# A bias table written to DRAM by broadcast transfers straight from on-chip memory, instead of through a one-row copy in DRAM

## The chip, the cores and the metric

One core of a Trainium2 chip. The metric is the device time of one execution in microseconds (us). TensorE (PE) does matmuls and transposes, VectorE (DVE), ScalarE (ACT) and GpSimd (POOL) do the elementwise work, SyncE (SP) issues most of the transfers. Each engine works through its own instructions in order and waits on semaphores. SBUF is the on-chip memory of 128 partitions, PSUM holds matmul results.

## The reference, cut to what matters

One layer of an encoder for 512 prompt positions and 64 sample positions (576 rows of 1024): norm, one input projection, two attention mixers, gated merge, feed-forward, a small extra embedding. The part that the change touches is the learned bias of mixer A, a number per head and clipped distance:

```python
rel = jnp.clip(q_pos[:, :, None] - k_pos[:, None, :], -REL_CLIP, REL_CLIP) + REL_CLIP
bias = jnp.moveaxis(rel_table.astype(jnp.float32)[:, rel], 0, 1)
s = jnp.where(band_mask(q_pos, k_pos)[None, :, None], s + bias[None], MASK_VALUE)
```

REL_CLIP is 128 and there are 8 heads. As the bias depends on the distance alone, the table of a head for 128 queries is one row of 384 numbers, shifted by one for each query.

## The kernel before, in words

Everything is kept transposed: 8 blocks of 128 features by 576 positions. Every matrix product is `project` (line 1354): the weights come in pieces of 128 x 512 numbers (256 KB), through a ring of four slots. A piece goes SP (transfer into `w_raw`, line 353), ACT (`w_hi`, line 632), POOL (`w_lo`, line 465), and PE then does three matmuls for each pair of high and low parts. SP may refill a slot once POOL is done with the piece in it. Pieces are counted through the whole kernel: 0 to 5 are those of the first attention unit (v, k and q of two A heads), 6 to 11 those of the second, and so on. There are twelve units, 4 of mixer A (two heads each) and 8 of mixer B. The projections of unit u+1 are spread between the attention steps of unit u.

At the start PE turns the input into the transposed layout (line 1393), and works at the v and k projections of unit 0 at the same time (`two_tasks`: 8 steps of 12 matmuls, each step as soon as its block of the input is split by ACT, line 668, and DVE, line 975). The q projection of unit 0, which uses pieces 4 and 5, is a plain `project` behind it, with 48 matmuls.

The bias table of mixer A is made at the start too:

- SP loads the 8 head rows into `band_sb` (8 partitions; line 366), and DVE fills the first 128 of the 384 numbers of each row by a copy (line 969), which sets `band_made`.
- SP waits for `band_made`, stores `band_sb` as 8 rows in DRAM (`band_row`, 12 KB; line 392), waits until it has landed (`row_kept`), and issues four transfers from DRAM to DRAM (line 395), one for each unit u. Each repeats the 768 numbers of two heads 128 times: `band_bias[u]`, 384 KB. Each has a semaphore of its own, `band_kept[u]`.
- POOL waits for `band_kept[u]` and loads the shifted window of 256 numbers for each of 128 queries into `tab_a` (`load_table`, line 473), for units 0 and 1 at the start, for 2 and 3 later. `finish_table` (lines 479, 482) fills in the rest of the table.

The order of all this is written out by hand. On POOL, what stands behind the two `load_table` of the start are the low parts of pieces 4 and 5, then `finish_table(0)`, then the low parts of pieces 6 to 9. On SP, pieces 6 and 7 stand behind the four table transfers. ACT does the high parts of pieces 6 to 9 behind its share of the input (lines 668 to 674).

Of the kernel before, what the change touches and what calls it, by code (L numbers as in the profile page):

```python
# [26 lines left out]
F32, F32R, I32 = mybir.dt.float32, mybir.dt.float32r, mybir.dt.int32  # L27
ALU, ACT, AX = mybir.AluOpType, mybir.ActivationFunctionType, mybir.AxisListType

P = 128  # L30
# [85 lines left out]
def encoder_layer(nc, x_prompt, x_sample, cache_a_k, cache_a_v, cache_b_k, cache_b_v, p_prompt, p_sample,  # L116
# [10 lines left out]
    NA = AW // P  # L127
# [4 lines left out]
    REL = rel_bias_reversed.shape[2] // 2  # L132
# [10 lines left out]


    BW = P + 2 * REL
    band_row = nc.dram_tensor("band_row", [2 * NA, BW], F32, kind="Internal").ap()
    band = nc.dram_tensor("band_bias", [NA, P, 2, BW], F32, kind="Internal").ap()

# [29 lines left out]
    with ExitStack() as ctx:  # L180
        def sb(name, shape, dt=F32, stack=ctx):
            return stack.enter_context(nc.sbuf_tensor(name, shape, dt))

        def sem(name):
            return ctx.enter_context(nc.semaphore(name))
# [14 lines left out]
        with ExitStack() as start:  # L200
# [8 lines left out]
            band_sb = sb("band_sb", [2 * NA, BW], F32, start)  # L209
# [52 lines left out]
        def x_bank(j):  # L262

            return (score, turn_out, proj[0], proj[1])[j if j < X_EARLY else j % 2]
# [12 lines left out]
        x_loaded = [sem(f"x_loaded{t}") for t in range(QB)]  # L277
        rows_loaded, lam_loaded, rel_loaded = sem("rows_loaded"), sem("lam_loaded"), sem("rel_loaded")
        band_made = sem("band_made")
        row_kept, band_kept = sem("row_kept"), [sem(f"band_kept{u}") for u in range(NA)]  # L280
        consts, dist_made = sem("consts"), sem("dist_made")
        vec = sem("vec")
        pool_own = sem("pool_own")
# [63 lines left out]
        def _(sp):  # L347
# [41 lines left out]
            sp.dma_start(lam_in[:, :, :], bass.AP(diff_lambda.tensor, 0, [[0, P], [64, 4], [1, 64]])  # L389
                         ).then_inc(lam_loaded, 16)  # L390
            sp.wait_ge(band_made, 1)
            sp.dma_start(band_row[:, :], band_sb[:, :]).then_inc(row_kept, 16)
            sp.wait_ge(row_kept, 16)
            for u in range(NA):
                sp.dma_start(band[u], bass.AP(band_row.tensor, 2 * u * BW, [[0, P], [BW, 2], [1, BW]])
                             ).then_inc(band_kept[u], 16)
            with sp.Fori(0, (NA - 2) // 2) as it:
                for v in range(2):
                    unit_pieces(0, Count(1 + v, [(it, 2)]), a_cols)
# [61 lines left out]
        def _(pool):  # L461
# [5 lines left out]

            def load_table(u):


                src = bass.AP(band.tensor, u * P * 2 * BW + P, [[2 * BW - 1, P], [BW, 2], [1, 2 * REL]])
                pool.wait_ge(band_kept[u], 16)
                pool.dma_start(tab_a[u % 2][:, :, TW - 2 * REL:TW], src).then_inc(tab_loaded[u % 2], 16)

            def finish_table(u):
# [26 lines left out]
            for p in range(2, RING):  # L502
# [5 lines left out]
            pool.dma_start(cv[:, :].rearrange("p (j n) -> p j n", n=P),  # L508
                           cav[:, 0:P].rearrange("(j p) n -> p j n", p=P)).then_inc(cv_loaded, 16)
            for u in range(2):  # L510
                load_table(u)

            for n in range(2):
# [40 lines left out]
            for u in range(NA):  # L554
                if u >= 1 and u + 1 < NA:

                    finish_table(u + 1)
                unit(Count(u), "A", "A" if u + 1 < NA else "B", u % 2, "A" if u else None)
                if u + 2 < NA:
                    pool.wait_ge(biased, JOBS * (u + 1))  # L560
                    load_table(u + 2)
# [359 lines left out]
        def _(dve):  # L921
# [33 lines left out]
            def mean_x(t):  # L955
                n = rows(t)
                dve.wait_ge(x_squared, t + 1)
                dve.tensor_scalar(sq_x[0:n, t:t + 1], ss_x[0:n, t:t + 1], 1.0 / D, EPS, ALU.mult, ALU.add
                                  ).then_inc(x_mean, 1)

            def keep_x(j):

                dve.wait_ge(x_turned, j + 1)
                dve.tensor_copy(hT[:, j], x_bank(j)[:, 0:T]).then_inc(x_kept[0], 1)

            for t in range(QB - 1):
                mean_x(t)
            dve.wait_ge(rel_loaded, 16)
            dve.tensor_copy(band_sb[:, 0:P], band_sb[:, P:P + 1].broadcast_to([2 * NA, P])).then_inc(band_made, 1)

            for k in range(KB):
                if k % 2 == 0 and k + 2 < KB:
                    keep_x(k + 2)
                dve.wait_ge(g_hi, k + 1)
                dve.scalar_tensor_tensor(out=act_lo[:, k], in0=hT[:, k] if k else x_bank(0)[:, 0:T], scalar=gcol[:, G_PRE + k:G_PRE + k + 1],
                                         in1=act_hi[:, k].bitcast(F32), op0=ALU.mult, op1=ALU.subtract
                                             ).then_inc(g_split, 1)
                if k == 0:
                    keep_x(0)
                if k == RING:  # L980
                    mean_x(QB - 1)

# [707 lines left out]
```

## Time and profile before

| | |
|---|---|
| time, median of 3 runs | 1173.67 us (1173.4 to 1174.47) |
| the profiled execution's own time | 1173.4 us |
| its span | 1171.8 us |
| PE busy | 97% of the span |
| DVE, ACT, POOL busy | 41%, 36%, 43% |
| share of the chain that ended last | PE 91%, DVE 6% |

The span is what the profiler saw; the execution's time is 1.6 us longer. "L354" would be line 354 of the kernel. Of two times in front of a row, the first is the start since the span's start, the second the length, in us. A transfer's row shows only its issue by a queue; when it lands is told in the transfer views. The core has 16 DMA engines, and the share of a queue is the time of its packets over 16 engines' time.

### The profile page before, as it was taken

How to read it: one execution, taken by the hardware profiler on the slowest of the kernel's cores; microseconds unless marked ns; L12 is line 12 of the kernel's file. 1: busy time of each engine (PE TensorE's matmuls, PEld its weight loads, DVE VectorE, ACT ScalarE, POOL GpSimd, SP SyncE). 2: the span in 40 equal slices, each digit the busy share in tenths (PEclk: the TensorE clock that was granted, in tenths of full speed). 3: DMA queues.
4: the chain of work that ended last, by engine and by line, in shares of the span. 5: the costliest groups of instructions: out<-in, count | busy, mean ns of one | idle time of the engine just before them, and what ended most of it. 6: DMA issues, size and time to landing. Idle time of an engine off the chain costs nothing.

```text
span 1171.8 us, 22786 instructions
## 1 busy us (share of the span) xinstructions
PE 1141.7 (97%) x8318; PEld 1085.8 (93%) x8318; DVE 482.7 (41%) x908; ACT 426.5 (36%) x905; POOL 504.0 (43%) x420
## 2 busy tenths in 40 slices
PE   6999999999999999999999899999999999999897
PEld 5888988888888889999999899999999999999897
DVE  3433344555554662112442367214313511442655
ACT  6344444444445444232223353212222221233352
POOL 4533334344543533333445554544434443444641
PEclk9999999999999999999999999999999999999899
DMA  7322222223223222232222212322222222222122
GB/s 218 110 85 90 79 84 70 69 84 93 84 77 88 84 84 64 81 101 81 81 81 82 62 55 74 106 81 81 81 82 86 82 81 81 81 81 86 48 73 81
DMA packets 165097, 98.78 MB, mean 84 GB/s; under 512 B 6393, under 2 KB 160242, under 8 KB 165042
## 3 DMA queue, kind: packets, MB, share of 16 engines
q1 hardware_dynamic: 160114, 83.62, 24.6%
q0 software_dynamic: 4928, 14.42, 3.7%
q8 instruction: 35, 0.57, 0.2%
q14 instruction: 20, 0.16, 0.0%
HBM read 88.57 MB, written 11.02 MB: 85 GB/s over the span
## 4 chain that ended last, share of the span: by engine, by line
PE 91%; DVE 6%; ACT 1%; issue 1%; DMA 1%; SPq 0%; DVEq 0%; ACTq 0%
PE proj L1354 75%; PE turn_out L1516 3%; PE score L1434 3%; PE turn_out L1495 2%; PE turn_out L1511 1%; DVE wide L1220 1%; PE turn_out L1466 1%; PE score L1441 1%; DVE hT L1249 1%; ACT prob L684 1%; DMA x_tm<-x_sample 1%; DVE prob L1043 1%; PE score L1382 1%; PE turn_out L1528 1%; DVE act_lo L1238 1%
## 5 line engine op out<-in xcount | busy, mean ns | idle before, releaser
L465 POOL TENSOR_TENSOR w_lo<-w_raw,w_hi 128x512 fp32r<-128x512 f32 x292 | 394.2, 1353 | 585.8 <-ACT w_hi L632 585.4
L1354 PE MATMUL proj<-act_hi,w_hi 128*128 128x288 f32 x1600 | 362.4, 308 | 8.6 <-DVE act_lo L1238 3.5
L1354 PE MATMUL proj<-act_lo,w_hi 128*128 128x288 f32 x1600 | 344.1, 297 | 0.0
L1354 PE MATMUL proj<-act_hi,w_lo 128*128 128x288 f32 x1600 | 343.4, 296 | 0.0
L632 ACT ACTIVATE w_hi<-w_raw 128x512 fp32r<-128x512 f32 x292 | 182.2, 627 | 378.8 <-PE proj L1354 377.8
L1354 PEld LDWEIGHTS proj<-act_hi,w_hi 128*128 128x128 f32 x1600 | 255.2, 190 | 29.2 <-issue 16.6
L1354 PEld LDWEIGHTS proj<-act_hi,w_lo 128*128 128x128 f32 x1600 | 258.8, 190 | 0.0
L1354 PEld LDWEIGHTS proj<-act_lo,w_hi 128*128 128x128 f32 x1600 | 258.7, 190 | 0.0
L1354 PE MATMUL proj<-mid_hi,w_lo 128*128 128x288 f32 x640 | 137.3, 295 | 0.0
L1354 PE MATMUL proj<-mid_hi,w_hi 128*128 128x288 f32 x640 | 137.3, 295 | 0.0
L1354 PE MATMUL proj<-mid_lo,w_hi 128*128 128x288 f32 x640 | 137.2, 295 | 0.0
L1354 PEld LDWEIGHTS proj<-mid_hi,w_hi 128*128 128x128 f32 x640 | 102.5, 188 | 0.2 <-DVE mid_lo L1277 0.2
L1354 PEld LDWEIGHTS proj<-mid_lo,w_hi 128*128 128x128 f32 x640 | 102.6, 188 | 0.0
L1354 PEld LDWEIGHTS proj<-mid_hi,w_lo 128*128 128x128 f32 x640 | 102.5, 188 | 0.0
L684 ACT ACTIVATE prob<-prob,neg_max 128x128 f32<-128x128 f32 (+4 forms) x108 | 62.6, 580 | 100.8 <-DVE neg_max L1043 100.8
L1296 DVE TENSOR_TENSOR wide<-proj,wide 128x576 f32 x24 | 18.2, 758 | 124.1 <-PE proj L1354 124.1
L708 ACT ACTIVATE probT<-turn_out 128x512 f32<-128x512 f32 (+3 forms) x88 | 37.9, 430 | 46.4 <-PE turn_out L1495 35.8
L1274 DVE SCALAR_TENSOR_TENSOR up_a<-up_t 128x576 f32<-128x576 f32 x32 | 52.3, 1633 | 1.1
L837 ACT ACTIVATE mid_hi<-up_a 128x576 f32 (+1 forms) x32 | 22.0, 687 | 69.9 <-DVE up_a L1274 69.9
L1043 DVE CUSTOM_DVE_ANT_0 prob<-score,tab_b 128x128 f32<-128x128 f32 (+4 forms) x80 | 41.1, 541 | 14.1 <-PE score L1434 10.8
L1516 PE MATMUL turn_out<-v_tm,probT 128*128 128x64 f32 (+1 forms) x320 | 45.1, 280 | 0.1
L1516 PEld LDWEIGHTS turn_out<-v_tm,probT 128*128 128x128 f32 x320 | 39.8, 191 | 5.4 <-ACT probT L708 4.1
(203 smaller groups left out, 1082.9 us busy)
## 6 DMA issues: line engine op xcount, KB each, us to landing
w_raw<-w_in SPq DMA_DIRECT2D x72, 256.0 KB, 2.9
w_raw<-w_up SPq DMA_DIRECT2D x64, 256.0 KB, 2.8
w_raw<-w_down SPq DMA_DIRECT2D x64, 256.0 KB, 2.8
w_raw<-w_gate SPq DMA_DIRECT2D x32, 256.0 KB, 2.7
w_raw<-w_branch_b SPq DMA_DIRECT2D x16, 256.0 KB, 2.9
w_raw<-w_out SPq DMA_DIRECT2D x16, 256.0 KB, 2.8
w_raw<-w_ple_gate SPq DMA_DIRECT2D x16, 256.0 KB, 2.8
out<-k_tm POOLq DMA_DIRECT2D x12, 256.0 KB, 3.7
```

Of the source, the lines that this page charges most:

```text
L465: pool.tensor_tensor(w_lo[:, slot], w_raw[:, slot], w_hi[:, slot].bitcast(F32), ALU.subtract).then_inc(lo_done, 1)
L632: act.activation(w_hi[:, slot], w_raw[:, slot], ACT.Copy).then_inc(hi_done, 1)
L684: act.activation(prob[b][m][0:np_, 0:n], prob[b][m][0:np_, 0:n], ACT.Exp, scale=-1.0, bias=neg_max[0:np_, b, m:m + 1], accum_out=sums[0:np ...
L708: act.activation(probT[m][0:np_, 0:n], turn[0:np_, 0:n], ACT.Copy).then_inc(turn_free, 1)
L837: act.activation(block_of(mid_hi, n), up_a[:, :], ACT.Copy).then_inc(up_hi, 1)
L1043: last = dve.tensor_tensor_reduce(prob[b][m][rs, 0:n], score[rs, 512 * m:512 * m + n], tab, -1.0, 3e38, ALU.add, ALU.min, neg_max[rs, b, m ...
L1274: dve.scalar_tensor_tensor(out=up_a[:, :], in0=up_t[:, :], scalar=0.0, in1=up_t[:, :], op0=ALU.max, op1=ALU.mult).then_inc(up_ready, 1)
L1296: dve.tensor_tensor(halves(d), acc[b], halves(d), ALU.add).then_inc(proj_free[b], 1)
L1354: last = pe.matmul(out[:, h], w[:, slot, at], x[:, k, HALF * h:HALF * h + HALF], start=(k == 0 and s == 0), stop=(k == blocks - 1 and s == 2))
L1434: pe.matmul(score[:, 512 * m:512 * m + n], qT[par][h, P * i:P * i + P], kT[par][h, 0:n], start=True, stop=True).then_inc(scored, 1)
L1495: last = pe.transpose(turn[:, P * j:P * j + P], prob[i % 2][0 if i == QB - 1 else m][:, P * j:P * j + P], ident[:, :])
L1516: last = pe.matmul(outp[:, c], probT[m][:, P * j:P * j + P], v_tm[:, j, c], start=(j == 0), stop=(j == i))
```

## The change

`band_row` and its wait go. The four table transfers take the row from `band_sb` in SBUF itself, two partitions each, repeated 128 times by a step of zero. `band_bias` is laid out by head, then query, not by query, then head. The four semaphores become two, one for the first transfer and one for the other three together, and POOL waits for all three of the latter ahead of loading the table of unit 1. The DVE copy into `band_sb` moves from ahead of the first input block to behind the third (k == 2).

```diff
-    band_row = nc.dram_tensor("band_row", [2 * NA, BW], F32, kind="Internal").ap()
-    band = nc.dram_tensor("band_bias", [NA, P, 2, BW], F32, kind="Internal").ap()
+    band = nc.dram_tensor("band_bias", [2 * NA, P, BW], F32, kind="Internal").ap()
...
-        row_kept, band_kept = sem("row_kept"), [sem(f"band_kept{u}") for u in range(NA)]
+        band_kept = [sem("band_kept_first"), sem("band_kept_others")]
...
             sp.wait_ge(band_made, 1)
-            sp.dma_start(band_row[:, :], band_sb[:, :]).then_inc(row_kept, 16)
-            sp.wait_ge(row_kept, 16)
             for u in range(NA):
-                sp.dma_start(band[u], bass.AP(band_row.tensor, 2 * u * BW, [[0, P], [BW, 2], [1, BW]])
-                             ).then_inc(band_kept[u], 16)
+                sp.dma_start(band[2 * u:2 * u + 2], band_sb[2 * u:2 * u + 2].unsqueeze(1).broadcast_to([2, P, BW])
+                             ).then_inc(band_kept[min(u, 1)], 16)
...
             def load_table(u):
-
-                src = bass.AP(band.tensor, u * P * 2 * BW + P, [[2 * BW - 1, P], [BW, 2], [1, 2 * REL]])
-                pool.wait_ge(band_kept[u], 16)
+                src = bass.AP(band.tensor, 2 * u * P * BW + P, [[BW - 1, P], [P * BW, 2], [1, 2 * REL]])
                 pool.dma_start(tab_a[u % 2][:, :, TW - 2 * REL:TW], src).then_inc(tab_loaded[u % 2], 16)
...
             for u in range(2):
+                pool.wait_ge(band_kept[u], (1, NA - 1)[u] * 16)
                 load_table(u)
...
             for t in range(QB - 1):
                 mean_x(t)
-            dve.wait_ge(rel_loaded, 16)
-            dve.tensor_copy(band_sb[:, 0:P], band_sb[:, P:P + 1].broadcast_to([2 * NA, P])).then_inc(band_made, 1)
...
                 if k == 0:
                     keep_x(0)
+                if k == 2:
+
+                    dve.wait_ge(rel_loaded, 16)
+                    dve.tensor_copy(band_sb[:, 0:P], band_sb[:, P:P + 1].broadcast_to([2 * NA, P])
+                                    ).then_inc(band_made, 1)
```

The program's own rows for SP around the table transfers, first before. Behind the names of the tiles stand the sizes of the destination's access pattern.

```order
12 L353 DMA w_raw<-w_in 128x4x128 [waits lo_done] x2
13 L389 DMA lam_in<-diff_lambda 128x256
14 L392 DMA band_row<-band_sb 8x384 [waits band_made]
15 L395 DMA band_bias<-band_row 128x768 [waits row_kept]
16 L395 DMA band_bias<-band_row 128x768 x3
```

And of the changed kernel:

```order
12 L352 DMA w_raw<-w_in 128x4x128 [waits lo_done] x2
13 L388 DMA lam_in<-diff_lambda 128x256
14 L392 DMA band_bias<-band_sb 256x1x384 [waits band_made]
15 L392 DMA band_bias<-band_sb 256x1x384 x3
```

One transfer and one wait are gone; the four others now write 256 rows of 384 numbers rather than 128 rows of 768. Their source pattern, which these rows don't show, is 2 partitions by 128 repeats by 384 numbers; before it was 128 repeats by 768 numbers.

POOL at the start, before:

```order
15 L506 DMA ck<-cache_a_k 128x4x128
16 L508 DMA cv<-cache_a_v 128x4x128
17 L473 DMA tab_a<-band_bias 128x2x256 [waits band_kept0]
18 L473 DMA tab_a<-band_bias 128x2x256 [waits band_kept1]
19 L465 TENSOR_TENSOR w_lo<-w_raw,w_hi 128x512 [waits hi_done] x2
20 L479 COPY tab_a<-tab_a 128x2x384 [waits tab_loaded0]
```

And of the changed kernel:

```order
15 L501 DMA ck<-cache_a_k 128x4x128
16 L503 DMA cv<-cache_a_v 128x4x128
17 L468 DMA tab_a<-band_bias 128x2x256 [waits band_kept_first]
18 L468 DMA tab_a<-band_bias 128x2x256 [waits band_kept_others]
19 L462 TENSOR_TENSOR w_lo<-w_raw,w_hi 128x512 [waits hi_done] x2
20 L474 COPY tab_a<-tab_a 128x2x384 [waits tab_loaded0]
```

The order is the same, only the second wait is now for transfers 2 to 4 together; the two low parts in row 19 are those of pieces 4 and 5.

## Rows read from the trace of the kernel before

**Rows 1.** The page: busy times, the hardware queue, the chain by engine.
```profile
PE 1141.7 (97%) x8318; PEld 1085.8 (93%) x8318; DVE 482.7 (41%) x908; ACT 426.5 (36%) x905; POOL 504.0 (43%) x420
...
q1 hardware_dynamic: 160114, 83.62, 24.6%
...
PE 91%; DVE 6%; ACT 1%; issue 1%; DMA 1%; SPq 0%; DVEq 0%; ACTq 0%
```

**Rows 2.** The chain that ended last, 0 to 60 us: start, length, work.
```profile
12.03 0.36 PE score L1393
...
12.50 0.12 PE proj L1393
12.64 0.76 DVE hT L964
13.40 0.74 DVE act_lo L975
...
14.38 3.22 PE proj L1354 x12
...
18.75 2.13 PE proj L1354 x12
...
23.96 1.78 PE proj L1354 x12
...
31.39 2.61 PE proj L1354 x18
34.09 0.77 DVE vT L998
34.91 6.66 PE proj L1354 x48
```

**Rows 3.** POOL in order of time, 9 to 90 us.
```profile
26.63 0.95 POOL L506 DMA_DIRECT2D ck<-cache_a_k  x1
27.58 0.77 POOL L508 DMA_DIRECT2D cv<-cache_a_v  x1
28.32 1.43 POOL L473 DMA_DIRECT2D tab_a<-band_bias  x2
29.76 2.53 POOL L465 TENSOR_TENSOR w_lo<-w_raw,w_hi 128x512 fp32r<-128x512 f32 x2
```

**Rows 4.** SP in order of time, 9 to 90 us.
```profile
16.59 0.33 SPq L392 DMA_DIRECT2D band_row<-band_sb  x1
18.99 2.47 SPq L395 DMA_DIRECT2D band_bias<-band_row  x4
21.58 63.98 SPq L353 DMA_DIRECT2D w_raw<-w_in  x15
```

**Rows 5.** DVE in order of time, 9 to 90 us.
```profile
11.76 0.85 DVE L969 COPY band_sb<-band_sb 8x128 f32<-8x128 f32 x1 [1.19 <-DMA band_sb<-rel_bias]
...
19.47 1.54 DVE L975 SCALAR_TENSOR_TENSOR act_lo<-hT,gcol,act_hi 128x576 fp32r<-128x576 f32 x2
24.00 0.76 DVE L964 COPY hT<-score 128x576 f32<-128x576 f32 x1 [2.99 <-PE score L1393]
```

**Rows 6.** Transfers, 20.2 to 20.8 us: the packets, the share of 16 engines.
```profile
DMA packets 29, 0.09 MB, mean 148 GB/s; under 512 B 0, under 2 KB 0, under 8 KB 29
...
q1 hardware_dynamic: 29, 0.09, 36.8%
```

**Rows 7.** Transfers, 21.6 to 25 us: the same.
```profile
DMA packets 312, 0.85 MB, mean 251 GB/s; under 512 B 34, under 2 KB 34, under 8 KB 312
...
q1 hardware_dynamic: 312, 0.85, 96.6%
```

**Rows 8.** Transfers issued in 19 to 30 us: count, size, median us to landing.
```profile
band_bias<-band_row SPq DMA_DIRECT2D x4, 384.0 KB, 5.5
...
tab_a<-band_bias POOLq DMA_DIRECT2D x2, 256.0 KB, 4.6
ck<-cache_a_k POOLq DMA_DIRECT2D x1, 256.0 KB, 4.7
cv<-cache_a_v POOLq DMA_DIRECT2D x1, 256.0 KB, 4.6
```

## The prediction, as made before the changed kernel was run

> **What bounds the kernel now.** I read the page first: PE is busy 97% of the span and holds 91% of the chain that ended last [rows 1]. So time is gained only where PE waits, and whatever makes PE wait in one place is added whole, as no later stage has idle time in which to make it good. What the change touches lies in the first 45 us, so I went on to the chain of waits there [rows 2], and to the timelines of POOL, SP and DVE beside it [rows 3 to 5]. In the chain the reader is to see that neither the table nor a wait for it appears. The work that starts at 34.91 is the q projection of unit 0 (48 matmuls). It was released by DVE freeing its accumulator (34.09 + 0.77), not by its weights: their low parts (pieces 4 and 5) were made by POOL from 29.76 on, 2.53 for two, so the first was there at 31.03, 3.9 us early [rows 3]. That 3.9 us is the cover of everything that stands ahead of it on POOL.
>
> **The parts of the change.**
>
> *The copy on DVE moves.* It took 0.85 at 11.76 and was over at 12.61 [rows 5]. Next in line was the copy of an input block, started at 12.64 because PE's transposes ended at 12.62 (12.50 + 0.12) [rows 2]. So taking it out there gains 0 to 0.1 us. In its new place it stands between the two operations of the row at 19.47; DVE then has 2.99 us idle ahead of 24.00 [rows 5], and PE's fourth step, which needs the second of them, starts at 23.96 [rows 2] while the second would end at 21.01 + 0.85 = 21.9. Cost 0, cover 2.1 us. The copy would be over, and band_made set, between 20.4 and 21.1 instead of 12.6. SP was at that wait at 16.59, so SP now stands there about 4 us.
>
> *The DRAM row and its wait go.* SP lost 16.59 to 18.99 with them, 2.4 us [rows 4]. The four table transfers were issued from 18.99; now they can be from about 20.7 (20.4 to 21.2). On SP the table is 1.7 us later than before, not earlier. Behind them on SP are pieces 6 and 7, before at 21.58, now at about 23.2. Neither wait that goes was in the chain: gain 0.
>
> *The four transfers change their source.* This is the term that decides. The bytes are the same, 4 x 384 KB. Before, each had 128 as the outermost count on both sides, and they ran on all engines: 96.6% of 16 at 251 GB/s [rows 7], which is 1.6 us each. Now the source's outermost count is 2 (two partitions, each repeated 128 times), and the destination is 256 rows of 1.5 KB. No row shows a transfer of that shape, so I bound it from both sides. If it is still dealt out over 16 engines, it costs what it did: 1.6 us each, 6.3 in all. If it is dealt out by the outermost count that both sides share, 2 engines do it all, each 128 packets of 1.5 KB in each transfer, 512 packets in all. One engine's pace: 36.8% of 16 x 0.6 us over 29 packets of 3 KB is 122 ns a packet where the engines are little loaded [rows 6], 25 GB/s; 96.6% of 16 x 3.4 over 312 is 168 ns where they are full, 18 GB/s [rows 7]; and over all of the queue's 512-byte packets 24.6% of 16 x 1171.8 over 160114 is 28.8 ns, 18 GB/s [rows 1]. A packet of 1.5 KB is then 61 to 84 ns, and I take 65, near the little loaded end (14 engines are idle) with a little more for the smaller packet. 512 x 65 ns = 33.3 us; the ends are 31.2 and 43. I take the two engines, since the outermost count is the one thing in the pattern that changed by more than a layout, and since a step of zero inside it leaves two distinct rows to deal out.
>
> The Trainium skill bears on this: "DMA: Bandwidth & Descriptors", section "Why a DMA increments its semaphore by 16 and not by 1", says that the number of engines is the largest up to 16 that divides the slowest dimension of both access patterns. By that rule it is 2 here, and it speaks against this change; no run shown so far has such a transfer.
>
> *What waits for it.* Packets began about 1.4 us behind the first issue, as before (18.99 to 20.4, the start of the transfers in the stretch of rows 6; an estimate). So 20.7 + 1.4 = 22.1 to 55.4. In this time POOL's own loads ck, cv and the first table (256 KB each [rows 8]) put 16 KB each on the same two engines, at 18 GB/s 0.9 us each: 58.1. All four are then in. POOL has come to its wait for band_kept_others at about 31 (the first transfer lands at 22.1 + 8.3, and then the first tab_a load is issued), and stays there till 58.1. Behind it on POOL stand the load of the second table (1.43 / 2 = 0.7) and the low part of piece 4 (2.53 / 2 = 1.27) [rows 3]: 60.1, and PE starts at 60.2 in the place of 34.91. That is 25.3 us.
>
> *What else is late.* Pieces 6 and 7 are on all 16 engines, two of which are busy with the table; they land some 2 us behind it, at about 60 to 61, and PE wants them only after the 48 matmuls, 6.7 us on. Piece 8 goes out when the low part of piece 4 is made, as before. The table of unit 0 has landed long ago. The second one has 35 us. None adds anything.
>
> *PE starts anew.* After its idle time at the start, the first 12 matmuls took 3.22 us from 14.38 and the next group of 12 took 2.13 from 18.75, against 1.78 at 23.96 [rows 2], with the granted clock at full all that time. After 25 us of idling I expect the same: 1.4 + 0.35, and a quarter us for what stands there in the place of transposes: 2.0 us. Bounds 0 and 3.
>
> **The sum,** against the profiled execution's own 1173.4 us (the median shown is 1173.67, 0.3 above): 25.3 + 2.0 - 0.05 = 27.3, so 1200.7; I say 1201. With 61 ns, no sharing and no slow start it is 33.3 - 31.2 + 2.7 + 2.0 = 6.8 less, 1194; with 84 ns and 3 for the start it is 9.7 + 1 more, 1211.
>
> **The rivals.**
>
> *Not slower: the transfers are spread over 16 engines.* Then they run from 22.1 for 6.3 us and all four are in by about 29.4 (before: the median was 5.5 from issue to landing [rows 8], and the last issue ended at 21.46; everything is 1.7 later). POOL comes to its second wait at about 29.0 [rows 3], waits up to 0.5 us, and the cover of 3.9 us takes it. The result is 1173.4 plus or minus 0.2. The place is the source pattern of SP's four transfers; it decides from 8 engines on (1024 packets / 8 x 84 ns = 10.8, in by 32.9, plus 0.7 and 1.27 for POOL: just in time for 34.91; 4 engines would cost 6 to 11 us). For it: the destination has 256 rows. Against it: the rows of the source cannot be shared out without cutting the repeated dimension. Chance 0.16.
>
> *Much slower: the two engines hinder each other.* Both read next-door partitions. If they only take turns, all 1024 packets stand in a row: 1024 x 65 = 66.6, 33 us more, 1234; a half-way case gives 1218. For it: nothing in the profile has two engines on two partitions. Against it: every weight transfer has 16 engines on 128 partitions without such a loss. Chance 0.18.
>
> "SBUF — State Buffer" of the Trainium skill, section "Door 1: The DMA port swizzle", puts partitions 0 to 3 behind one port, which carries 27.6 GB/s as it was measured. By that figure 1.57 MB take an estimated 57 us and the time would be 1225; no row here shows it.
>
> *Faster.* The one true gain on PE's path is the 0.1 us at 12.64. To be 2.3 us (0.2%) faster, a wait in the first 35 us would have to be due to the table, and the chain has none. Chance 0.02.
>
> **How the numbers follow.** The two-engine case has 0.62 (1194 to 1211), the hindered one 0.18 (to 1236), the spread one 0.16, something between (5 to 15 us slower, from an uneven dealing) 0.02, faster 0.02. The predicted time is that of the likeliest, 1201. The range holds the first two cases, 0.80: 1193 to 1236. What this measurement can tell from no change is about 0.2%, 2.3 us: faster 0.02, same 0.15, slower 0.83.
>
> **What would show it.** In the chain of waits of the changed kernel, a piece of POOL and of a transfer of the table should stand between about 35 and 60 us. POOL should stand idle ahead of its second tab_a load, released by a transfer of band_bias. The four transfers should have landing times that climb by some 8 us each, to about 35, and in 31 to 55 us the mean share of the 16 engines should be near 2/16 = 0.125 with about 45 GB/s. Pieces 6 and 7 should show landing times of over 30 us. From 60 us on, all stages should have their old lengths. The forecast is wrong if the share in that stretch is high and short (then the spread case), if the landing times climb by 13 to 17 us (the hindered one), or if PE starts the q projection before 40 us.

## The result, and the profile after

The changed kernel takes 1224.99 us (median of 4 runs, 1224.72 to 1225.34) against 1173.54 for the kernel before (4 runs): a ratio of 1.0445, 95% interval 1.043 to 1.0459. It is 51.5 us slower, 24 more than the 27 us that I forecast; the time lies between my likeliest case (1201) and its hindered rival (1234). It is inside the stated range of 1193 to 1236 only because that range took in the rival; the likeliest case by itself ended at 1211.

The page of the changed kernel, the lines that answer to [rows 1]:

```profile
PE 1141.7 (93%) x8318; PEld 1085.9 (89%) x8318; DVE 480.1 (39%) x908; ACT 426.8 (35%) x905; POOL 503.5 (41%) x420
...
PE   6119999999999999999999989999999999999897
...
PE 85%; DVE 5%; DMA 4%; SPq 2%; ACT 1%; issue 1%; POOL 0%; ACTq 0%; DVEq 0%
PE proj L1353 71%; DMA band_bias<-band_sb 4%; PE turn_out L1515 3%; PE score L1433 3%; PE turn_out L1494 2%; SPq L392 2%; PE turn_out L1510 1%; DVE wide L1219 1%; PE turn_out L1465 1%; PE score L1440 1%; DMA x_tm<-x_sample 1%; DVE hT L1248 1%; ACT prob L680 1%; DVE prob L1042 1%; PE turn_out L1527 1%
```

PE has the busy time it had, 1141.7 us; slower matmuls after the stall and faster ones elsewhere cancel in it, as the last section shows. The two slices of PE at 1 (each slice is 30.6 us) are nearly the whole change, and a transfer of the table has appeared in the chain. Its part between 15 and 96 us, in order of time (start, length, work), which answers to [rows 2]:

```profile
15.67 3.22 PE proj L1353 x12
...
21.56 0.14 DVE band_sb L977
21.72 0.76 SPq L392
22.47 0.05 issue
22.52 3.87 SPq L392
26.43 15.52 SPq L392
41.95 0.04 issue
41.99 43.01 DMA band_bias<-band_sb
85.00 0.28 issue
85.28 0.72 POOL tab_a L468
86.02 1.29 POOL w_lo L462
87.30 0.14 issue
87.44 8.61 PE proj L1353 x48
```

From 21.72 to 85 nothing is in the chain but the table: SP issuing its transfers (the issue of the third takes 15.52 us) and then the last one's data. The 48 matmuls of the q projection start at 87.44 instead of 34.91, 52.5 us later. 1.3 of these are older than the table: in this execution the first projection step started at 15.67, not 14.38, as the last input block landed later. The other 51.2 are the stall.

POOL, as in [rows 3], shows both waits, the first harmless and the second not:

```profile
39.82 0.70 POOL L468 DMA_DIRECT2D tab_a<-band_bias  x1 [10.46 <-DMA band_bias<-band_sb]
85.28 0.72 POOL L468 DMA_DIRECT2D tab_a<-band_bias  x1 [44.76 <-DMA band_bias<-band_sb]
86.02 2.50 POOL L462 TENSOR_TENSOR w_lo<-w_raw,w_hi 128x512 fp32r<-128x512 f32 x2
```

The first wait ends at 39.8 and the second at 85.3, three transfers later. That is 15 us for each transfer, the sign that the prediction gave for the hindered rival (13 to 17), not the 8 us of its likeliest case.

And the transfers of 55 to 60 us, the columns as in [rows 6]:

```profile
DMA packets 84, 0.13 MB, mean 26 GB/s; under 512 B 0, under 2 KB 84, under 8 KB 84
...
q1 hardware_dynamic: 84, 0.13, 11.9%
...
w_raw<-w_in SPq DMA_DIRECT2D x1, 256.0 KB, 27.9
```

A share of 11.9% of 16 engines is 1.9 engines, so two engines carry the table, as I had assumed. But 11.9% of 16 x 5 us over 84 packets is 113 ns for each, not 65, and the two together move 26 GB/s. The last line is the weight piece issued on SP behind the table: it lands after 27.9 us. In the kernel before, the same piece (6) landed 7.4 us after its issue. That the outermost count sets the number of engines agrees with the rule in "DMA: Bandwidth & Descriptors" of the Trainium skill that the prediction cited.

### The profile page after: what moved, and what is told of

The parts are those of the page before. It is cut to its first block, busy times and chain, and to the rows that moved or that the text cites. A ratio compares the mean times of both kernels' runs of the same rounds, so it can differ in the third digit from the quotient of the medians.

```text
span 1224.5 us, 22783 instructions
## 1 busy us (share of the span) xinstructions
PE 1141.7 (93%) x8318; PEld 1085.9 (89%) x8318; DVE 480.1 (39%) x908; ACT 426.8 (35%) x905; POOL 503.5 (41%) x420
## 4 chain that ended last, share of the span: by engine, by line
PE 85%; DVE 5%; DMA 4%; SPq 2%; ACT 1%; issue 1%; POOL 0%; ACTq 0%; DVEq 0%
PE proj L1353 71%; DMA band_bias<-band_sb 4%; PE turn_out L1515 3%; PE score L1433 3%; PE turn_out L1494 2%; SPq L392 2%; PE turn_out L1510 1%; DVE wide L1219 1%; PE turn_out L1465 1%; PE score L1440 1%; DMA x_tm<-x_sample 1%; DVE hT L1248 1%; ACT prob L680 1%; DVE prob L1042 1%; PE turn_out L1527 1%
## 5 line engine op out<-in xcount | busy, mean ns | idle before, releaser
L1515 PEld LDWEIGHTS turn_out<-v_tm,probT 128*128 128x128 f32 x320 | 39.8, 191 | 5.5 <-ACT probT L704 4.2
```

Of the source, the lines that this page charges most:

```text
L1515: last = pe.matmul(outp[:, c], probT[m][:, P * j:P * j + P], v_tm[:, j, c], start=(j == 0), stop=(j == i))
```

## The experiments

All are ratios to the kernel before, run beside them on the same chip.

| kernel | median us | ratio, 95% interval |
|---|---|---|
| two_doors | 1198.31 | 1.021 [1.0189, 1.023] |
| row_from_dram | 1200.56 | 1.0229 [1.0208, 1.0249] |
| a_head_each | 1219.59 | 1.0391 [1.037, 1.0412] |
| eight_neighbours | 1197.2 | 1.0202 [1.0184, 1.0221] |
| eight_doors | 1173.58 | 0.9995 [0.9985, 1.0004] |
| low_parts_first | 1220.29 | 1.0399 [1.038, 1.0418] |
| copy_back | 1223.85 | 1.0429 [1.041, 1.0448] |
| copy_moved_alone | 1173.51 | 1.0001 [0.9992, 1.001] |

The open question was where the second half of the stall came from. My theory, the "shared door": partitions 0 to 3 and 4 to 7 of on-chip memory are each read through one path, so that two engines that read neighbours share its 26 GB/s. The rival, the "slow engine": an engine needs 113 to 120 ns for such a packet, whatever the other does.

**two_doors: the same two engines, the two rows four partitions apart**

```diff
-            sp.dma_start(band_sb[:, P:BW], rev[:, 0:2 * REL]).then_inc(rel_loaded, 16)
+            sp.dma_start(band_sb[0:NA, P:BW], rev[0:2 * NA:2, 0:2 * REL]).then_inc(rel_loaded, 16)
...
+            sp.dma_start(band_sb[NA:2 * NA, P:BW], rev[1:2 * NA:2, 0:2 * REL]).then_inc(rel_loaded, 16)
...
-                sp.dma_start(band[2 * u:2 * u + 2], band_sb[2 * u:2 * u + 2].unsqueeze(1).broadcast_to([2, P, BW])
+                sp.dma_start(band[2 * u:2 * u + 2], band_sb[u:2 * NA:NA].unsqueeze(1).broadcast_to([2, P, BW])
```

> The changed kernel, but the 8 head rows lie on other partitions of band_sb, so that the two rows of one transfer are four partitions apart (u and u+4) and not next door. Still two engines, 512 packets each. Theory 'shared door' (the pace of 26 GB/s is that of the one reading path which neighbouring partitions share): each engine goes at its own pace of about 65 ns a packet, the table takes 33 us instead of 61, PE starts the q projection near 60 and the time is about 1198 to 1202. Rival 'slow engine' (an engine takes 120 ns for such a packet whatever the other does): nothing changes, 1225.

Measured: 1198.31 us. The transfers of 35 to 45 us:

```profile
DMA packets 318, 0.50 MB, mean 50 GB/s; under 512 B 4, under 2 KB 310, under 8 KB 318
...
q1 hardware_dynamic: 308, 0.47, 12.4%
```

The share is again that of two engines, but 12.4% of 16 x 10 us over 308 packets is 64 ns, and the pace is 50 GB/s. (The 50 GB/s take in ten packets of another queue; the table's own 308 packets make 47.) Apart from a second small load that puts the rows in their places, nothing but the partition numbers differs from the changed kernel. The rival falls: the engine is not slow, its neighbour is in the way.

**row_from_dram: two engines, the source in DRAM**

```diff
+            sp.dma_start(band_row[:, :], band_sb[:, :]).then_inc(row_kept, 16)
+            sp.wait_ge(row_kept, 16)
             for u in range(NA):
-                sp.dma_start(band[2 * u:2 * u + 2], band_sb[2 * u:2 * u + 2].unsqueeze(1).broadcast_to([2, P, BW])
+                sp.dma_start(band[2 * u:2 * u + 2], bass.AP(band_row.tensor, 2 * u * BW, [[BW, 2], [0, P], [1, BW]])
```

> The changed kernel with the source of the four transfers back in DRAM (the one-row copy and its wait are back), but with the outermost count of 2 kept. 'Shared door' (in SBUF): two engines, each at 61 to 70 ns a packet, 31 to 36 us, begun 2.4 us later: 1200 to 1205. 'Slow engine' or a limit on the side of the destination: 61 us, 1227. If the outermost count did not set the number of engines, it would be the kernel before: 1174.

Measured: 1200.56 us. The transfers of 38 to 44 us:

```profile
DMA packets 188, 0.30 MB, mean 51 GB/s; under 512 B 4, under 2 KB 180, under 8 KB 188
...
q1 hardware_dynamic: 178, 0.27, 11.9%
```

Two engines, 64 ns a packet, 51 GB/s, although the source is the one that the kernel before read. So a pattern with 2 outermost is dealt out to 2 engines from DRAM too, and the destination is not what slows the changed kernel. The stall has two causes that add up, and two_doors, which has no row in DRAM either, divides them: 24.5 us come from the 2 engines (1198.31 against 1173.83 for the kernel before beside it), and 26.7 more from reading the two rows through one door (1224.99 against 1198.31). row_from_dram is 2.3 us above two_doors. Of these the landing of the row in DRAM takes 1.38 in its chain of waits; the rest is no more than the scatter of the starts.

**a_head_each: all 16 engines, one partition at a time**

```diff
-            for u in range(NA):
-                sp.dma_start(band[2 * u:2 * u + 2], band_sb[2 * u:2 * u + 2].unsqueeze(1).broadcast_to([2, P, BW])
-                             ).then_inc(band_kept[min(u, 1)], 16)
+            for h in range(2 * NA):
+                sp.dma_start(band[h:h + 1], band_sb[h:h + 1].unsqueeze(1).broadcast_to([1, P, BW])
+                             ).then_inc(band_kept[min(h // 2, 1)], 16)
```

> The changed kernel with eight transfers, one for each head, from one partition each; the outermost count that is not 1 is then 128 on both sides. If the outermost count sets the engines, all 16 take part. 'Shared door': the pace stays at 26 GB/s, 61 us in all, 1225, and the engines' busy share is near 1 instead of 0.12. 'Slow engine': 1024 packets / 16 x 120 ns = 7.7 us, no wait, 1173 to 1175.

Measured: 1219.59 us, some 5 us under the 1225 that I gave. The transfers of 66 to 70 us:

```profile
DMA packets 75, 0.11 MB, mean 27 GB/s; under 512 B 4, under 2 KB 75, under 8 KB 75
...
q1 hardware_dynamic: 75, 0.11, 85.0%
```

The share is 0.85 of 16 engines and they move 27 GB/s: an engine holds a packet for 85% of 16 x 4 us / 75 = 725 ns. A transfer view with all engines "busy" is here one with eight times the engines and the same bytes. The expected time was missed by these 5 us. In the traces the table takes 56.9 us from first issue to landing instead of 63.3 and starts 1.1 us earlier; why 16 engines get 27 to 28 GB/s out of one partition, and two get 26 out of two, is left open.

**eight_neighbours and eight_doors: one transfer of all eight heads, side by side or four partitions apart**

```diff
-            for u in range(NA):
-                sp.dma_start(band[2 * u:2 * u + 2], band_sb[2 * u:2 * u + 2].unsqueeze(1).broadcast_to([2, P, BW])
-                             ).then_inc(band_kept[min(u, 1)], 16)
+            sp.dma_start(band[:, :, :], band_sb[:, :].unsqueeze(1).broadcast_to([2 * NA, P, BW])
+                         ).then_inc(band_kept[0], 16)
```

In eight_doors `band_sb` has 32 partitions, a head's row stands on partitions 4h to 4h + 3, and the source is `band_sb[0:8 * NA:4]`.

> The changed kernel with one transfer for all eight heads from partitions 0 to 7 side by side: 8 engines, four to a door. 'Shared door' at 26 to 28 GB/s each: 786 KB behind each of the two doors, 28 to 30 us, in by about 52 to 54, PE at about 56: 1194 to 1197. If the door's width had grown with the engines (no limit beyond the engines' own pace), it would be 1174 as with eight doors.

> The changed kernel with one transfer for all eight heads, whose rows lie on partitions 0, 4, 8, ... 28 of band_sb (three more small loads fill the partitions between). Outermost counts 8 and 1024, so 8 engines. 'Shared door': each engine has a path of its own, 128 packets x 65 ns = 8.3 us, in by about 33, PE at most 1 us late: 1173 to 1175. 'Slow engine': 128 x 120 = 15.4 us, in by about 40, PE 7 us late: 1181.

Measured: 1197.2 us side by side, 1173.58 four apart (10 runs, 13 of before beside them). The transfers of eight_neighbours in 35 to 40 us:

```profile
DMA packets 163, 0.25 MB, mean 50 GB/s; under 512 B 0, under 2 KB 163, under 8 KB 163
...
q1 hardware_dynamic: 163, 0.25, 43.8%
```

and of eight_doors in 23.4 to 24.4 us:

```profile
DMA packets 128, 0.20 MB, mean 197 GB/s; under 512 B 0, under 2 KB 128, under 8 KB 128
...
q1 hardware_dynamic: 128, 0.20, 52.0%
```

Both use half of the engines. On partitions 0 to 7 they move 50 GB/s, at 43.8% of 16 x 5 us / 163 = 215 ns a packet; on 0, 4, ... 28 they move 197, at 65 ns. The pace goes with the number of groups of four partitions: one 26, two 50, eight 197, and with the latter the engines' own 65 ns are the limit. No run reads exactly one group of four; its size follows from three runs together. Next-door rows share 26 GB/s (the changed kernel), rows four apart don't (two_doors), and eight in a row have just twice one group's pace. The sum for eight_doors holds; eight_neighbours is 0.2 us above the top of its range. In eight_doors the table is in at 32.2, and POOL's wait is covered, as its rows and the chain show:

```profile
32.26 1.42 POOL L469 DMA_DIRECT2D tab_a<-band_bias  x2 [3.13 <-DMA band_bias<-band_sb]
33.69 2.56 POOL L463 TENSOR_TENSOR w_lo<-w_raw,w_hi 128x512 fp32r<-128x512 f32 x2
```

```profile
34.87 0.77 DVE vT L998
35.68 6.66 PE proj L1354 x48
```

The first of the low parts is made at 35.0, and PE starts 35.68 released by DVE, as in the kernel before. With 3.13 us of wait the cover is all but used up: DVE ends at 35.64. This version keeps the idea of the change (no row in DRAM, no second wait on SP) and loses nothing; but it gains nothing either, since nothing waited for the table in the first place. No version of the table beats the kernel before by more than can be measured.

**low_parts_first: pieces 4 and 5 ahead of POOL's waits**

```diff
+            for n in range(2):
+                lo_part(Count(RING + n))
             for u in range(2):
                 pool.wait_ge(band_kept[u], (1, NA - 1)[u] * 16)
                 load_table(u)
-
-            for n in range(2):
-                lo_part(Count(RING + n))
             finish_table(0)
```

> The changed kernel with POOL making the low parts of pieces 4 and 5 ahead of its two waits for the table. If POOL's wait were all that holds PE, the time would fall to about 1174 to 1180. My theory: the stall has a second door behind it, pieces 6 and 7, whose transfers stand behind the table on SP's queue (they land at 85.7). PE does the q projection at 35.5 and then waits for piece 6 from 42 on, for as long as before less these 48 matmuls (8.6 us in the changed kernel, as they come cold): 1216 to 1219.

Measured: 1220.29 us, 4.7 less than the changed kernel. The chain, and behind it ACT's row for the high parts of pieces 6 to 8:

```profile
41.14 43.12 DMA band_bias<-band_sb
...
86.37 1.24 POOL w_lo L462
87.74 3.22 PE proj L1352 x12
```

```profile
85.18 2.14 ACT L627 ACTIVATE w_hi<-w_raw 128x512 fp32r<-128x512 f32 x3 [48.66 <-DMA w_raw<-w_in]
```

PE did the q projection by 41.7 and then stood until the low part of piece 6. By the chain this still comes through POOL's second wait for the table (until 84.55), as that low part stands behind it on POOL too. But the chain alone does not show the second door. ACT's row does: the data of piece 6, queued behind the table, was not there before 85.18, so that POOL (86.37) could have been at most some 0.6 us earlier without any wait for the table. My theory of the second door stands in this sense. Of its size, 1216 to 1219 was expected, and the two runs took 1218.99 and 1221.59: the step that was to be saved is 8.3 us (87.74 against 96.05, where the 48 matmuls end in the changed kernel), but PE is just as cold afterwards and pays about 1.6 us at the first 12 matmuls (3.22 against 1.60 for such a group at 95.19) and more at the transposes behind them (1.04 us for four, against 0.44 later).

**copy_back and copy_moved_alone: the DVE copy by itself**

In copy_back the two lines stand ahead of the loop over the input blocks in the changed kernel again; copy_moved_alone is the kernel before with them at k == 2.

> The changed kernel with the DVE copy back in its old place, ahead of the first input block. With the table's 61 us on the path, its start counts: SP could issue at about 17.9 instead of 21.7, so all ends 3.5 to 4 us earlier, 1221. My prediction's step 'the move costs 0' would hold only if nothing waited for the table: then 1225.

> The kernel before with only the DVE copy moved behind the third input block. The table is then 2 us later on SP (issue of the four from about 23 instead of 19), which the 3.9 us of cover on POOL should just take: 1173.5 to 1174. If the cover is shorter than I read it, 1175 to 1176.

Measured: 1223.85 and 1173.51 us. In copy_back SP issues the first table transfer at 17.96 instead of 21.72, and the q projection starts at 84.16 instead of 87.44:

```profile
17.96 0.75 SPq L392
...
40.34 41.38 DMA band_bias<-band_sb
...
84.16 9.07 PE proj L1350 x48
```

So the start is 3.3 us earlier in the traces, but the medians differ by 1.1 only (2 runs here, 4 there). Three more runs of the changed kernel took 1225.87 to 1227.28; with all seven its median is 1225.34 and the difference 1.5. Executions of one kernel scatter by over 1 us, and the first projection step began anywhere from 14.4 to 16.2. The expected 3.5 to 4 us are not confirmed: the direction is as expected, the size is left open. In the kernel before the move costs nothing (11 runs): there the four transfers are issued at 22.3, and POOL's loads at 29.31 wait for nothing.

## Why the prediction was off, by its own steps

- **What bounds the kernel, and the cover of 3.9 us:** held. But for some 2 us of slow matmuls, all that was lost is a wait of PE's. eight_doors uses 3.1 us of the cover without a loss.
- **The copy on DVE:** held. It took 0.21 us at 21.48 in the changed kernel and DVE still waited for the next transposes. It took 0.21 in every traced kernel where POOL stood idle beside it; where POOL was making a low part it took longer and ended 0.08 us behind POOL's, 0.85 in the kernel before and 0.66 in copy_back. "Cost 0" was true of DVE; SP waited 3.9 us for it (in the waits, `SPq L392 <- DVE band_sb L977`), which the change then pays, by 1.1 to 1.5 us (medians) or 3.3 (trace).
- **The row and its wait:** no gain, as said, in the kernel before. In the changed kernel the row would be on the path: with it, row_from_dram is 2.3 us slower than two_doors.
- **Two engines instead of 16:** held, share 11.9% (changed kernel) and 12.4% (two_doors).
- **The price of a packet, 65 ns:** this step failed, the term of the sum for the four transfers (33.3 us). A packet took 113 ns, and the table took from 21.72 to 85.0, 63.3 us with the start, where I had 37.4 (20.7 to 58.1). I read the price from packets of engines that had nothing in common on the source's side and used it for two engines on next-door partitions. For other partitions it is right to 1 ns (64 in two_doors, 65 in eight_doors); two_doors is at 1198.31, 2.7 us under the 1201 of my sum. The mechanism stood in the text as the hindered rival, with a chance of 0.18, and was priced there by taking turns at 65 ns each (1234), too high by 9. 6 of these are the pace: two packets of 1.5 KB go by in 118 ns (1024 in 60.5 us at 26 GB/s), not 130, and the prediction's sum then gives 1228. "SBUF — State Buffer" of the Trainium skill, section "Door 1: The DMA port swizzle", puts partitions 0 to 3 behind one port at 27.6 GB/s. The traces agree, with 26 GB/s for one group of four, 50 for two and 197 for eight. That the estimate from the page's figure, 1225, met the median to the microsecond is in part luck, as the 1228 show.
- **The slow start after the stall, 2.0 us:** held in size. The 48 matmuls take 8.61 us instead of 6.66, 1.95 more. The time is not 2 us longer for it against the profile before, since in that one the clock fell once elsewhere, as the last section says.
- **Pieces 6 and 7:** they landed when the table did, as said. I had not seen that SP itself would be held (35.98 us for the issue of four transfers) nor what low_parts_first shows, that they would be a stall of their own.

The sum with the measured price: 52.5 us later at the q projection (of which 1.3 are the older start), 1.95 for the slow clock, 1.8 regained elsewhere, makes 52.7 by the spans (1224.5 against 1171.8). By the medians it is 51.5, as the profiled execution of the changed kernel was not among its fastest.

## What to carry to other kernels

Before you replace a copy in DRAM by a direct repeat from on-chip memory, write down the two access patterns as the program has them: how many engines the outermost counts leave, and how many groups of four partitions the source rows lie in. A zero step inside the pattern costs nothing in bytes and can cost a factor of eight in engines, and another two in the door. And look at what is queued behind such a transfer, on SP and on the engine that waits for it: here the tables of later units, which were not needed yet, held up the weights that PE needed at once.

## What the runs showed of the hardware that I had not expected

- One group of four partitions (0 to 3, then 4 to 7) gave 26 GB/s with two engines reading it and 27 with sixteen; two groups gave 50 with eight engines. The engines' busy share says nothing of this: it was 0.12, 0.85 and 0.44 in these three.
- A transfer on two of the engines held the later ones of its queue, which use all 16: piece 6, which lands after 7.4 us in the kernel before, needed 27.9 (issue at 57.83 in the changed kernel), while the load of the first table on POOL's queue, issued at 39.82 in the midst of the table's transfers, had landed after 10.2.
- After the stall the granted clock was 0.50 for the first matmuls:

```profile
42.00:85.00 43.00, 0.00 (x0) 0.00 (x0) 0.00 (x0) 0.00 (x0) 0.00 (x0) 0.50 0.16 39
87.44:91.00 3.56, 3.56 (x15) 3.56 (x16) 0.00 (x0) 0.00 (x0) 3.50 (x5) 0.50 0.58 177
```

  The columns are the stretch, then the busy time and count of PE, PEld, DVE, ACT and POOL, the granted clock, the transfers' share and GB/s. A clock of 0.50 is the 1.2 GHz level. At the start of the kernel the matmuls are as slow (3.22 us for 12), and the clock's row there reads 1.00; the duration is the better witness.
- In the profiled execution of the kernel before, the clock was 0.72 in 1092 to 1098 us, behind a short idle time of PE; in that of the changed kernel it stayed at 1.00 in the same place, 52.53 us later, with as much idle time. That fits most of the 1.8 us by which the rest of the changed kernel seems faster (from the start of the q projection to the end 1137.1 us with the slow start in it, against 1136.9): in the 78 us up to this point PE did 575 matmuls in the changed kernel and 564 in the kernel before, both in 76.34 us of busy time. It is also a reason to distrust differences of 2 us between two single traces.
